# Third stage of a streaming encoder step: query projection by single heads, branch products in two PSUM halves

## The chip, the cores and the metric

One Trainium2 chip, eight cores, one program on all of them. Each core has a matrix engine (TensorE, PE in the profile; its weight loads are shown apart as PEld), VectorE (DVE), ScalarE (ACT), GpSimd (POOL) and SyncE (SP), which only issues DMAs. The metric is the device time in microseconds of the slowest core. The kernel before takes 1598.31 us (median of three runs, 1598.13 to 1617.46).

## The reference

A one-layer encoder step on 512 prompt tokens and 8 x 16 sample tokens, D_MODEL = 2048. What matters here is what follows attention:

```python
merged = sigmoid(ga) * (ya @ w_branch_fox) + sigmoid(gb) * (yb @ w_branch_band)
x = x + g1 * (merged @ w_out)
xf = rmsnorm(x, norm_ffn) * (1 + sc2) + sh2
# PEER: 8 heads, 128 x 128 product keys, 16 experts of each head
q = (xf @ w_query).reshape(T, 8, 2, 128)
s = einsum('thcd,hcnd->thcn', q, sub_keys)
s1, i1 = top_k(s[:, :, 0], 16);  s2, i2 = top_k(s[:, :, 1], 16)
top_s, top_c = top_k((s1[..., :, None] + s2[..., None, :]).reshape(T, 8, 256), 16)
e = take(i1, top_c // 16) * 128 + take(i2, top_c % 16)
h = gelu(einsum('thkd,td->thk', expert_u[e], xf))
x = x + g2 * einsum('thk,thkd->td', softmax(top_s) * h, expert_v[e])
```

Each token so needs 128 rows of `expert_u` and 128 rows of `expert_v`, each of 8 KB, chosen by the search.

## The kernel before

Each core owns 80 tokens: 16 sample tokens and one chunk of 64 prompt tokens. Stage one and two (`mix_stage`) are the adaptive modulation, the input projection and both attentions. The third stage is the first part of `final_stage` (L1020 on); the expert part ends it.

All weights come through one ring, `weight_raw`, of 8 buffers with one 512 KB tile (128 x 1024) each, in a fixed order (`plan`). SyncE issues tile n when tile n - 8 has been used up (`WeightStream.load`). In the third stage a tile is used by `whole_product` (L299) as two matmuls of 512 columns: the 80 tokens are the stationary operand, the weights move. A full f32 matmul shows as two PE records.

The third stage on TensorE runs in this order:

1. Branch products, 8 blocks of 512 columns, 4 tiles each: four of the fox branch, then four of the band branch. Each block takes one of two PSUM slots (`take_slot`: banks 0 and 1, or 2 and 3). VectorE multiplies it by the sigmoid gates (L1257, L1259) and adds (L1261) into `merged`.
2. `turn_own`: 16 transposes of `merged` (L1111), VectorE copies them to `mixed` (L1249), 16 feature chunks by 80 tokens. TensorE waits for all of it.
3. Output product with `w_out`, 4 blocks of 8 tiles. VectorE multiplies by the modulation and adds into `x_own` (L1269, L1271), ScalarE squares with a sum (L1199).
4. After the last block VectorE forms `gain` (L1273, 2048 wide), the mean, the root (ScalarE L1202), its reciprocal, then `x_norm` in two passes of four blocks (L1285, L1289). `turn_own` again, and the copies.
5. Query product, 4 blocks of 8 tiles, two heads each. Behind each block TensorE waits for ScalarE's copy (L1213), transposes (L1134), waits for the copy (L1215), multiplies by the keys (L1141), and goes on; ScalarE copies the scores (L1218). VectorE then searches the two heads (`retrieve`, L1303 to L1353): about 40 small operations, with a semaphore wait between dependent steps.
6. Two last modulation blocks (`w_ada`, 16 tiles, L236), then the transpose of the expert indices `found` (L1150). VectorE turns these into `expert_index`, and only then GpSimd issues the first gather.

SyncE's list also holds other loads between weight tiles: the first four blocks of `ada_rows` and `x_own` ahead of the output tiles (L1082, L1085), after 8 tiles of `w_out` the other ten blocks of `ada_rows` (1600 KB) and `norm_ffn` (640 KB, L1087), and `sub_keys` (1 MB) behind `w_out`.

The expert part gathers 80 tokens' rows of `expert_u`, then of `expert_v`, one indirect DMA of 1 MB each into a ring of 6 buffers.

## Time and profile before

| | |
|---|---|
| median of the runs | 1598.31 us |
| the profiled execution | 1596.21 us |
| its span, slowest core (core 2) | 1594.4 us |
| spans of the other cores | 1561.1 to 1591.1 us |
| PE, DVE, ACT, POOL busy | 88%, 36%, 17%, 20% |
| DMA | 437 MB, mean 274 GB/s |
| third stage, core 2 | 854.3 to 1076.3 us |
| expert part, core 2 | 1076.3 to 1594.4 us |

Times in the rows are microseconds from the start of the span of core 2. PE busy is time in which a matmul was in flight, whatever its speed; the granted clock (PEclk) is a share of 2.4 GHz.

### The profile page before, as it was taken

What the parts mean: (1) busy time and instruction counts of PE and PEld (TensorE: products, weight loads), DVE (VectorE), ACT (ScalarE), POOL (GpSimd) and SP (SyncE); (2) the same over time, 40 slices, a digit from 0 to 9 for tenths busy, and PEclk for the clock granted to TensorE, in tenths of its full rate; (3) what the DMA queues carried; (4) which work ended last, traced back from release to release, by engine and by line L of the source; (5) the groups of instructions that cost most, each with busy time, mean ns of one, the idle gap of its engine ahead of it and who ended that gap; (6) DMA issues with size and microseconds to landing.
All of it is one profiled execution on the core that took longest, in us unless ns stands there. A gap on an engine that the chain in (4) does not pass through costs nothing. (4 is left out here: it accounts for less than half of the span.)

```text
span 1594.4 us, 16696 instructions; the slowest of 8 cores (1561.1 to 1594.4 us)
## 1 busy us (share of the span) xinstructions
PE 1407.2 (88%) x6988; PEld 828.2 (52%) x6988; DVE 572.4 (36%) x933; ACT 267.6 (17%) x356; POOL 326.6 (20%) x242
## 2 busy tenths in 40 slices
PE   6799899999999989999978987986666667999997
PEld 4378755678777757688733332324444442222221
DVE  2344543233223323232342203686777773000002
ACT  2122323222222211222222000111111110000000
POOL 0234120212222212222201000003223332333230
PEclk9899988789999989999989998999999999999999
DMA  9998687567778765866679997779999999999995
GB/s 294 330 296 291 213 254 224 189 198 233 242 246 243 237 222 190 265 219 204 195 260 308 315 304 241 257 257 319 345 335 340 335 343 339 337 345 336 340 338 196
DMA packets 103003, 437.41 MB, mean 274 GB/s; under 512 B 15768, under 2 KB 16032, under 8 KB 81440
## 3 DMA queue, kind: packets, MB, share of 16 engines
q1 hardware_dynamic: 71424, 260.41, 51.3%
q0 software_dynamic: 23040, 167.78, 30.7%
q10 hardware_dynamic: 8464, 8.15, 1.7%
q8 instruction: 55, 0.90, 0.2%
q14 instruction: 20, 0.16, 0.0%
HBM read 430.72 MB, written 5.57 MB: 274 GB/s over the span
## 5 line engine op out<-in xcount | busy, mean ns | idle before, releaser
L181 POOL TENSOR_TENSOR weight_lo<-weight_raw,weight_hi 128x1024 fp32r<-128x1024 f32 x66 | 158.9, 2416 | 531.2 <-ACT weight_hi L170 531.2
L170 ACT ACTIVATE weight_hi<-weight_raw 128x1024 fp32r<-128x1024 f32 x162 | 171.5, 1059 | 541.9 <-PE psum L320 238.1
L1180 PE MATMUL psum<-expert_rows,group_weights 128*32 128x512 f32 x640 | 244.9, 600 | 6.0 <-DVE group_weights L1389 5.2
L1378 DVE CUSTOM_DVE_ANT_0 expert_rows<-expert_rows,psum 128x2048 f32<-128x2048 f32 x80 | 183.0, 2288 | 68.5 <-DMA expert_rows<-in_expert_u,expert_index 68.4
L1170 PE MATMUL psum<-token_hi,pick_token 128*128 128x512 f32 x320 | 134.2, 419 | 80.0 <-DVE hidden L1378 79.2
L181 DVE TENSOR_TENSOR weight_lo<-weight_raw,weight_hi 128x1024 fp32r<-128x1024 f32 x96 | 121.6, 1270 | 145.2 <-ACT weight_hi L170 145.0
L320 PE MATMUL psum<-xm_hi,weight_hi 128*128 128x264 f32 x800 | 169.8, 295 | 2.4 <-DVE value_or_pad L1004 1.2
L320 PE MATMUL psum<-xm_lo,weight_hi 128*128 128x264 f32 x800 | 167.2, 291 | 0.0
L320 PE MATMUL psum<-xm_hi,weight_lo 128*128 128x264 f32 x800 | 167.1, 291 | 0.0
L1180 PEld LDWEIGHTS psum<-expert_rows,group_weights 128*32 128x32 f32 x640 | 63.3, 110 | 187.1 <-issue 150.1
L1430 POOL DMA_INDIRECT expert_rows<-in_expert_u,expert_index x80 | 75.0, 938 | 380.3 <-DVE expert_index L1364 216.5
L236 PE MATMUL psum<-weight_raw,const_cond 128*32 128x512 f32 x768 | 133.1, 642 | 15.4 <-DMA weight_raw<-in_w_ada 15.4
L320 PEld LDWEIGHTS psum<-xm_hi,weight_hi 128*128 128x128 f32 x800 | 129.6, 197 | 8.6 <-issue 6.4
L320 PEld LDWEIGHTS psum<-xm_lo,weight_hi 128*128 128x128 f32 x800 | 129.1, 196 | 0.0
L320 PEld LDWEIGHTS psum<-xm_hi,weight_lo 128*128 128x128 f32 x800 | 128.8, 196 | 0.0
L1171 PE MATMUL psum<-token_lo,pick_token 128*128 128x512 f32 x320 | 125.7, 393 | 0.0
L1170 PEld LDWEIGHTS psum<-token_hi,pick_token 128*128 128x128 f32 x320 | 59.9, 187 | 124.9 <-DVE hidden L1378 112.5
L305 PE MATMUL psum<-weight_raw,mixed 128*80 128x512 f32 x256 | 114.5, 608 | 6.3 <-DMA weight_raw<-in_w_out 4.1
L1430 POOL DMA_INDIRECT expert_rows<-in_expert_v,expert_index x80 | 74.8, 935 | 173.9 <-PE psum L1180 157.7
L293 PE MATMUL psum<-weight_hi,xm_hi 128*80 128x512 f32 x192 | 81.1, 422 | 12.3 <-DVE weight_lo L181 9.2
L1394 DVE COPY weight_raw<-psum 128x512 f32<-128x512 f32 x4 | 2.5, 684 | 245.8 <-PE psum L1180 245.8
L305 PEld LDWEIGHTS psum<-weight_raw,mixed 128*80 128x80 f32 x256 | 38.9, 154 | 78.3 <-issue 70.0
(230 smaller groups left out, 1337.7 us busy)
## 6 DMA issues: line engine op xcount, KB each, us to landing
weight_raw<-in_w_ada SPq DMA_DIRECT2D x192, 512.0 KB, 8.3
weight_raw<-in_w_wide SPq DMA_DIRECT2D x96, 512.0 KB, 7.8
weight_raw<-in_w_kv SPq DMA_DIRECT2D x48, 512.0 KB, 7.0
weight_raw<-in_w_branch SPq DMA_DIRECT2D x32, 512.0 KB, 5.8
weight_raw<-in_w_out SPq DMA_DIRECT2D x32, 512.0 KB, 8.9
weight_raw<-in_w_peer_query SPq DMA_DIRECT2D x32, 512.0 KB, 5.0
weight_raw<-in_w_kv_first SPq DMA_DIRECT2D x16, 512.0 KB, 9.0
x_features<-in_x_features SPq DMA_DIRECT2D x4, 1056.0 KB, 12.3
```

Source lines behind the costliest of these rows:

```text
L170: act.activation(self.hi[j % SPLIT][:], self.raw[:, n % RAW], ACT.Copy).then_inc(self.rounded, 1)
L181: eng.tensor_tensor(self.lo[j % SPLIT][:], self.raw[:, n % RAW], self.hi[j % SPLIT][:].bitcast(F32), ALU.subtract).then_inc(self.divided[w ...
L236: mm = pe.matmul(bank[q * QUAD:(q + 1) * QUAD, :], self.cond_act[:, chunk, :], w[:, kk * WIDE:(kk + 1) * WIDE], start=(chunk < 4), stop=(c ...
L293: pe.matmul(out, x_hi(chunk), w_hi[:, at], start=(chunk == 0), stop=False, skip_group_check=True)
L305: mm = pe.matmul(out, x(chunk), w[:, kk * WIDE:(kk + 1) * WIDE], start=(chunk == 0), stop=(chunk == tiles * KPT - 1), skip_group_check=True)
L320: mm = pe.matmul(out[h][:, 0:HALF], w[:, at], x[:, chunk, h * HALF:(h + 1) * HALF], start=(chunk == 0 and j == 0), stop=(chunk == DC - 1 a ...
L1170: pe.matmul(out, one, x_hi[:, at], start=True, stop=False)
L1171: mm = pe.matmul(out, one, x_lo[:, at], start=False, stop=True)
L1180: mm = pe.matmul(c.bank(n)[g * QUAD:(g + 1) * QUAD, :], wide_w[:, t, :], rows[:, i % RING, n * WIDE:(n + 1) * WIDE], start=(t < GROUPS), s ...
L1378: dve.tensor_tensor_reduce(out=rows[:, t % RING, :], in0=rows[:, t % RING, :], in1=c.bank(4 * (t % 2), 4), scale=1.0, scalar=0.0, op0=ALU. ...
L1394: dve.tensor_copy(sums[:, at], c.bank(n)).then_inc(copied, 1)
L1430: pool.indirect_dma_start(out=rows[:, i % RING, :], out_offset=None, in_=table, in_offset=bass.IndirectOffsetOnAxis(ap=idx_t[:, t:t + 1], ...
```

## The change

Five edits, all in the third stage; the tiles of the first two stages, the order of loads and the expert part stay.

- The four fox blocks go to banks 4 to 7 and take no slot; only the four band blocks do.
- `merged` is transposed in two halves: the first behind the third band block, the second behind the fourth. The first output product starts when the first half is copied and waits for the second half in its middle (`second_half`).
- The norm: `gain` is formed after the first output block, each block's `x_own * gain` right after its `x_own`, and one operation per block then does both the multiply by the reciprocal root and the shift.
- The query product runs by heads: 8 blocks of 256 columns, 4 tiles each, four matmuls per tile, in banks 6 and 7 in turn. The transposes of head m - 1 stand behind the first tile of head m, its scores behind the third. `w_query` is laid out for this on the host (`head_tiles`).
- The search runs after each head, and the choice of the indices (`choose`) once for two heads, its two one-hot products side by side in two pieces of `cand`.

```diff
+HEAD = 2 * P
+HEAD_TILES = DC * HEAD // TILE
...
-def whole_product(ws, pe, out, x, tiles):
+def whole_product(ws, pe, out, x, tiles, second_half=None):
     for i in range(tiles):
+        if second_half and i == tiles // 2:
+            pe.wait_ge(*second_half)
         w = ws.next_whole(pe)
         for kk in range(KPT):
             chunk = i * KPT + kk
             mm = pe.matmul(out, x(chunk), w[:, kk * WIDE:(kk + 1) * WIDE], start=(chunk == 0),
                            stop=(chunk == tiles * KPT - 1), skip_group_check=True)
         mm.then_inc(ws.whole_used, 1)
-    ws.c.full_at.append((ws.whole_used, ws.used_whole))
+    return ws.whole_used, ws.used_whole
...
+        q_rows = merged[:, 0:2 * HEAD].rearrange("t (b n) -> t b n", n=HEAD)
+        q_t = sb("peer_q_t", [P, 2, 2, OWN])
...
+                for g in range(NBLK):
+                    fox_full.append(whole_product(ws, pe, c.bank(NBLK + g)[0:OWN, :], lambda i: y_t[:, 0, i, :], H // KPT))
+                ready = []
+                for g in range(NBLK):
                     a, _ = c.take_slot(pe)
-                    r = g // NBLK
-                    whole_product(ws, pe, a[0:OWN, :], lambda i: y_t[:, r, i, :], H // KPT)
-                def turn_own(src, blocks_ready=None):
-                    for half in range(2):
-                        slot = c.take_slot(pe)
-                        if blocks_ready:
-                            pe.wait_ge(blocks_ready, (half + 1) * NBLK // 2)
-                        for i in range(8):
-                            mm = pe.transpose(slot[i // 4][:, (i % 4) * OWN:(i % 4 + 1) * OWN],
-                                              src[:, (half * 8 + i) * P:(half * 8 + i + 1) * P], k["ident"][0:OWN, 0:OWN])
-                        mm.then_inc(c.out_ready, 1)
-                        c.count_fill()
-                pe.wait_ge(c.out_read, c.filled)
-                turn_own(merged)
-                pe.wait_ge(c.out_read, c.filled)
+                    c.full_at.append(whole_product(ws, pe, a[0:OWN, :], lambda i: y_t[:, 1, i, :], H // KPT))
+                    ready.append(c.filled)
+                    if g == 2:
+                        pe.wait_ge(c.out_read, ready[1])
+                        halves = [turn_half(merged, 0)]
+                pe.wait_ge(c.out_read, ready[3])
+                halves.append(turn_half(merged, 1))
                 for n in range(NBLK):
                     a, _ = c.take_slot(pe)
-                    whole_product(ws, pe, a[0:OWN, :], lambda i: mixed[:, i, :], WIDE_TILES)
-                turn_own(x_norm, sem["modulated"])
-                pe.wait_ge(c.out_read, c.filled)
+                    if n == 0:
+                        pe.wait_ge(c.out_read, halves[0])
+                    c.full_at.append(whole_product(ws, pe, a[0:OWN, :], lambda i: mixed[:, i, :], WIDE_TILES,
+                                                   (c.out_read, halves[1]) if n == 0 else None))
+                for half in range(2):
+                    pe.wait_ge(sem["modulated"], (half + 1) * NBLK // 2)
+                    halves[half] = turn_half(x_norm, half)
                 pe.wait_ge(keys_in, 16)
-                for n in range(NBLK):
+                def query_turn(m):
                     a, _ = c.take_slot(pe)
-                    whole_product(ws, pe, a[0:OWN, :], lambda i: mixed[:, i, :], WIDE_TILES)
-                    filled = c.filled
-                    a, _ = c.take_slot(pe)
-                    pe.wait_ge(c.out_read, filled)
-                    for i in range(4):
-                        mm = pe.transpose(a[:, i * OWN:(i + 1) * OWN], q_rows[:, n % 2, i * P:(i + 1) * P], k["ident"][0:OWN, 0:OWN])
+                    pe.wait_ge(query_in, m + 1)
+                    for i in range(2):
+                        mm = pe.transpose(a[:, i * OWN:(i + 1) * OWN], q_rows[:, m % 2, i * P:(i + 1) * P], k["ident"][0:OWN, 0:OWN])
                     mm.then_inc(c.out_ready, 1)
                     c.count_fill()
-                    filled = c.filled
+                def query_scores(m):
+                    turned = c.filled
                     a, _ = c.take_slot(pe)
-                    pe.wait_ge(c.out_read, filled)
-                    for i in range(4):
-                        mm = pe.matmul(a[0:OWN, i * P:(i + 1) * P], q_t[:, n % 2, i, :], keys[:, 4 * n + i, :], start=True, stop=True)
+                    pe.wait_ge(c.out_read, turned)
+                    for i in range(2):
+                        mm = pe.matmul(a[0:OWN, i * P:(i + 1) * P], q_t[:, m % 2, i, :], keys[:, 2 * m + i, :], start=True, stop=True)
                     mm.then_inc(c.out_ready, 1)
                     c.count_fill()
+                for m in range(H):
+                    if m >= 2:
+                        pe.wait_ge(query_in, m - 1)
+                    for i in range(HEAD_TILES):
+                        if m == 0 and i in (0, HEAD_TILES // 2):
+                            pe.wait_ge(c.out_read, halves[2 * i // HEAD_TILES])
+                        w = ws.next_whole(pe)
+                        for kk in range(TILE // HEAD):
+                            chunk = i * (TILE // HEAD) + kk
+                            mm = pe.matmul(c.bank(6 + m % 2)[0:OWN, 0:HEAD], mixed[:, chunk, :], w[:, kk * HEAD:(kk + 1) * HEAD],
+                                           start=(chunk == 0), stop=(chunk == DC - 1))
+                        mm.then_inc(ws.whole_used, 1)
+                        if m and i == 0:
+                            query_turn(m - 1)
+                        if m and i == 2:
+                            query_scores(m - 1)
+                    query_full.append((ws.whole_used, ws.used_whole))
+                query_turn(H - 1)
+                query_scores(H - 1)
...
+                for m in range(H):
+                    act.wait_ge(*query_full[m])
+                    act.activation(q_rows[:, m % 2, :], c.bank(6 + m % 2)[0:OWN, 0:HEAD], ACT.Copy).then_inc(query_in, 1)
+                    a = query_slot(act, m, 0)
+                    act.activation(q_t[:, m % 2], a[:, 0:2 * OWN].rearrange("p (i t) -> p i t", t=OWN),
                                    ACT.Copy).then_inc(c.out_read, 1)
-                    a = query_slot(act, n, 2)
-                    act.activation(score[:, 4 * n:4 * n + 4, :], a[0:OWN, :].rearrange("t (m k) -> t m k", k=NKEY),
+                    a = query_slot(act, m, 1)
+                    act.activation(score[:, 2 * m:2 * m + 2, :], a[0:OWN, 0:HEAD].rearrange("t (m k) -> t m k", k=NKEY),
                                    ACT.Copy).then_inc(c.out_read, 1)
-                    if n:
-                        exp_best(n - 1)
+                    if m % 2 == 0 and m:
+                        exp_best(m // 2 - 1)
...
+                    if n == 0:
+                        dve.scalar_tensor_tensor(out=gain, in0=ada_rows[:, scale_at], scalar=1.0, in1=gain,
+                                                 op0=ALU.add, op1=ALU.mult).then_inc(sem["scaled"], 1)
+                        dve.wait_ge(sem["scaled"], NBLK + 1)
+                    dve.wait_ge(sem["x2"], n + 1)
+                    dve.tensor_tensor(x_norm[:, at], x_own[:, at], gain[:, at], ALU.mult).then_inc(sem["raised"], 1)
...
-                for first in range(0, NBLK, 2):
-                    blocks = [slice(n * WIDE, (n + 1) * WIDE) for n in (first, first + 1)]
-                    for at in blocks:
-                        dve.scalar_tensor_tensor(out=x_norm[:, at], in0=x_own[:, at], scalar=col[:, 2:3], in1=gain[:, at],
-                                                 op0=ALU.mult, op1=ALU.mult).then_inc(sem["xn"], 1)
-                    for j, at in enumerate(blocks):
-                        dve.wait_ge(sem["xn"], 2 + first + j + 1)
-                        dve.tensor_tensor(x_norm[:, at], x_norm[:, at], ada_rows[:, D + at.start:D + at.stop],
-                                          ALU.add).then_inc(sem["modulated"], 1)
-                keep_turned()
+                dve.wait_ge(sem["raised"], NBLK)
+                for n in range(NBLK):
+                    at = slice(n * WIDE, (n + 1) * WIDE)
+                    dve.scalar_tensor_tensor(out=x_norm[:, at], in0=x_norm[:, at], scalar=col[:, 2:3], in1=ada_rows[:, D + at.start:D + at.stop],
+                                             op0=ALU.mult, op1=ALU.add).then_inc(sem["modulated"], 1)
+                for half in range(2):
+                    keep_turned(half)
...
+                def search(h):
+                    lists = [(h, s) for s in range(2)]
                     for h, s in lists:
                         op = dve.max(top[:, h, s, 0:8], score[:, 2 * h + s, :])
                     after(op)
@@ -1316,46 +1349,48 @@
                         op = dve.max(top[:, h, s, 8:16], rest[:, 2 * h + s, :])
                     after(op)
                     for h, s in lists:
-                        op = dve.max_index(top_at[:, h, s, 8:16], top[:, h, s, 8:16], rest[:, 2 * h + s, :])
-                    after(op)
+                        dve.max_index(top_at[:, h, s, 8:16], top[:, h, s, 8:16], rest[:, 2 * h + s, :])
+                    grid = [OWN, TOPK, TOPK]
+                    after(dve.tensor_tensor(cand[:, h], top[:, h, 0, :].unsqueeze(2).broadcast_to(grid),
+                                            top[:, h, 1, :].unsqueeze(1).broadcast_to(grid), ALU.add))
+                    flat = cand.rearrange("t h a b -> t h (a b)")
+                    crest = rest.rearrange("t (h c) n -> t h (c n)", c=2)
+                    after(dve.max(best[:, h, 0:8], flat[:, h, :]))
+                    dve.max_index(best_at[:, h, 0:8], best[:, h, 0:8], flat[:, h, :])
+                    after(dve.match_replace(crest[:, h, :], best[:, h, 0:8], flat[:, h, :], LOWEST))
+                    after(dve.max(best[:, h, 8:16], crest[:, h, :]))
+                    after(dve.max_index(best_at[:, h, 8:16], best[:, h, 8:16], crest[:, h, :]))
...
+                    onehot = [cand[:, hs], cand[:, (2 * n + 2) % H:(2 * n + 2) % H + 2]]
                     for s in range(2):
-                        after(dve.tensor_tensor(cand[:, hs], k["iota"][0:OWN, :].unsqueeze(1).unsqueeze(1).broadcast_to(grid),
-                                                rank[:, s, hs].unsqueeze(3).broadcast_to(grid), ALU.is_equal))
-                        after(dve.tensor_tensor(cand[:, hs], cand[:, hs], top_atf[:, hs, s, :].unsqueeze(2).broadcast_to(grid),
-                                                ALU.mult))
-                        after(dve.tensor_reduce(chosen[:, s, hs, :], cand[:, hs], AX.X, ALU.add))
-                for n in range(NBLK):
-                    c.emptied = first_query + 3 * (n + 1)
+                        op = dve.tensor_tensor(onehot[s], k["iota"][0:OWN, :].unsqueeze(1).unsqueeze(1).broadcast_to(grid),
+                                               rank[:, s, hs].unsqueeze(3).broadcast_to(grid), ALU.is_equal)
+                    after(op)
+                    for s in range(2):
+                        op = dve.tensor_tensor(onehot[s], onehot[s], top_atf[:, hs, s, :].unsqueeze(2).broadcast_to(grid), ALU.mult)
+                    after(op)
+                    for s in range(2):
+                        op = dve.tensor_reduce(chosen[:, s, hs, :], onehot[s], AX.X, ALU.add)
+                    after(op)
+                for m in range(H):
+                    c.emptied = first_query + 2 * (m + 1)
                     dve.wait_ge(c.out_read, c.emptied)
-                    retrieve(n)
+                    search(m)
+                    if m % 2:
+                        choose(m // 2)
...
+def head_tiles(w):
+    d, n = w.shape
+    kt = TILE // HEAD
+    return np.ascontiguousarray(w.reshape(d // P // kt, kt, P, n // HEAD, HEAD).transpose(3, 0, 2, 1, 4)).reshape(-1, P, TILE)
...
+        "w_out": wide_tiles(a["w_out"][0]), "w_peer_query": head_tiles(a["w_query"][0]),
```

TensorE, from the first branch product to the second query block, before (`mixer_out` is the attention output, `mixed` the turned rows, `expert_rows` holds `merged`, the gates, the scores and the keys in this stage):

```order
L305 MATMUL psum<-weight_raw,mixer_out 80x512 x64
L1111 MATMUL psum<-const_ident,expert_rows 128x80 x16
L305 MATMUL psum<-weight_raw,mixed 80x512 x64
L1111 MATMUL psum<-const_ident,x_norm 128x80 x16
L305 MATMUL psum<-weight_raw,mixed 80x512 x16
L1134 MATMUL psum<-const_ident,expert_rows 128x80 x4
L1141 MATMUL psum<-expert_rows,peer_q_t 80x128 x4
L305 MATMUL psum<-weight_raw,mixed 80x512 x16
```

The same stretch of TensorE after the change, to the transposes of the second head:

```order
L309 MATMUL psum<-weight_raw,mixer_out 80x512 x56
L1109 MATMUL psum<-const_ident,expert_rows 128x80 x8
L309 MATMUL psum<-weight_raw,mixer_out 80x512 x8
L1109 MATMUL psum<-const_ident,expert_rows 128x80 x8
L309 MATMUL psum<-weight_raw,mixed 80x512 x64
L1109 MATMUL psum<-const_ident,x_norm 128x80 x16
L1165 MATMUL psum<-weight_raw,mixed 80x256 x20
L1143 MATMUL psum<-const_ident,expert_rows 128x80 x2
L1165 MATMUL psum<-weight_raw,mixed 80x256 x8
L1152 MATMUL psum<-expert_rows,peer_q_t 80x128 x2
L1165 MATMUL psum<-weight_raw,mixed 80x256 x8
L1143 MATMUL psum<-const_ident,expert_rows 128x80 x2
```

Eight transposes moved in front of the last branch block, and a query block's transposes and scores now stand inside the next head's product instead of between two products.

VectorE, from the last output block to the search, before:

```order
L1269 TENSOR_TENSOR expert_rows<-psum,ada_rows 80x512
L1271 TENSOR_TENSOR x_own<-x_own,expert_rows 80x512
L1273 SCALAR_TENSOR_TENSOR expert_rows<-ada_rows,expert_rows 80x2048
L1276 TENSOR_REDUCE norm_cols<-norm_cols 80x1
L1278 TENSOR_SCALAR norm_cols<-norm_cols 80x1
L1280 RECIPROCAL norm_cols<-norm_cols 80x1
L1285 SCALAR_TENSOR_TENSOR x_norm<-x_own,norm_cols,expert_rows 80x512 x2
L1289 TENSOR_TENSOR x_norm<-x_norm,ada_rows 80x512 x2
L1285 SCALAR_TENSOR_TENSOR x_norm<-x_own,norm_cols,expert_rows 80x512 x2
L1289 TENSOR_TENSOR x_norm<-x_norm,ada_rows 80x512 x2
L1249 COPY mixed<-psum 128x320 x4
```

and after:

```order
L1304 TENSOR_TENSOR expert_rows<-psum,ada_rows 80x512
L1306 TENSOR_TENSOR x_own<-x_own,expert_rows 80x512
L1312 TENSOR_TENSOR x_norm<-x_own,expert_rows 80x512
L1314 TENSOR_REDUCE norm_cols<-norm_cols 80x1
L1316 TENSOR_SCALAR norm_cols<-norm_cols 80x1
L1318 RECIPROCAL norm_cols<-norm_cols 80x1
L1323 SCALAR_TENSOR_TENSOR x_norm<-x_norm,norm_cols,ada_rows 80x512 x4
L1279 COPY mixed<-psum 128x320 x4
```

The 2048 wide operation left this place (it stands behind the first output block), and eight operations on `x_norm` became one and four.

## Rows read from the trace of the kernel before

**Rows 1.** Chain that ended last, 840 to 1100 us: start, us, what.

```profile
...
912.32 0.70 DVE expert_rows L1259
...
914.59 1.69 DVE mixed L1249 x4
...
918.30 15.98 DMA weight_raw<-in_w_out
...
934.42 43.11 PE psum L305 x96
...
978.96 2.20 DVE expert_rows L1273
...
981.88 1.41 DVE x_norm L1285 x2
...
988.50 0.90 DVE mixed L1249 x2
...
989.45 15.79 PE psum L305 x32
...
1005.26 0.60 ACT expert_rows L1213
...
1008.16 13.75 PE psum L305 x32
...
1058.16 0.99 PE psum L236 x8
...
1063.64 10.74 DMA weight_raw<-in_w_ada
...
1075.48 0.23 PE psum L1150
```

**Rows 2.** Windows: us, busy by engine, granted clock, DMA share, GB/s.

```profile
...
912.00:934.00 22.00, 15.56 (x49) 5.89 (x48) 3.78 (x8) 0.00 (x0) 0.00 (x0) 1.00 1.02 279
935.00:938.50 3.50, 3.50 (x6) 1.00 (x5) 0.00 (x0) 0.40 (x2) 0.00 (x0) 0.52 1.02 406
...
983.00:993.00 10.00, 6.15 (x21) 3.33 (x22) 7.90 (x12) 1.91 (x1) 0.00 (x0) 0.50 0.00 2
1000.00:1056.00 56.00, 51.05 (x145) 19.39 (x144) 42.48 (x182) 7.10 (x13) 0.00 (x0) 1.00 0.78 263
1080.00:1590.00 510.00, 417.40 (x1288) 178.32 (x1288) 194.19 (x182) 36.64 (x89) 146.84 (x157) 0.99 0.96 329
```

**Rows 3.** Timeline of TensorE between two query blocks: start, us, [idle before <-releaser].

```profile
...
1006.00 0.47 PE L1134 MATMUL psum<-const_ident,expert_rows 80*128 80x80 f32 x4 [0.77 <-ACT expert_rows L1213]
1007.09 1.07 PE L1141 MATMUL psum<-expert_rows,peer_q_t 128*80 128x128 f32 x8 [0.62 <-ACT peer_q_t L1215]
1008.00 13.90 PE L305 MATMUL psum<-weight_raw,mixed 128*80 128x512 f32 x32
```

**Rows 4.** Timeline of SyncE: the second load of ada_rows.

```profile
...
912.68 0.43 SPq L1082 DMA_DIRECT2D ada_rows<-ada_tokens  x1
```

**Rows 5.** DMA issues, 905 to 935 us: KB each, median us to landing.

```profile
...
weight_raw<-in_w_out SPq DMA_DIRECT2D x13, 512.0 KB, 14.6
ada_rows<-ada_tokens SPq DMA_DIRECT2D x1, 1600.0 KB, 17.4
```

**Rows 6.** Timeline of the weight loads, one of an output product.

```profile
...
976.50 0.15 PEld L305 LDWEIGHTS psum<-weight_raw,mixed 128*80 128x80 f32 x1 [0.28 <-issue]
```

**Rows 7.** Timeline of VectorE in the search of one block.

```profile
...
1008.83 0.87 DVE L1309 MAX8 top_keys<-expert_rows 80x8 f32<-80x128 f32 x4 [17.24 <-ACT expert_rows L1218]
...
1009.81 0.28 DVE L1312 FIND_INDEX8 top_keys_at<-top_keys,expert_rows 80x8 uint32<-80x128 f32 x1
1010.01 0.07 DVE L1313 MATCH_VALUE_LOAD expert_rows<-top_keys,expert_rows 80x8 f32 x1
...
1018.92 0.14 DVE L1339 COPY best_of_all<-best 80x2 f32<-80x2 f32 x1
...
1025.56 0.87 DVE L1309 MAX8 top_keys<-expert_rows 80x8 f32<-80x128 f32 x4 [1.62 <-ACT expert_rows L1218]
```

91 lines of the change are left out of this document (37 added, 54 removed).

## The prediction

> **What bounds the kernel now.** I read the page first, then the chain of waits of the third stage [rows 1], windows of clock and DMA, and the timelines of TensorE and VectorE. The expert part is bound by its gathers: over 510 us the DMA share is 0.96 [rows 2]. It starts when the expert indices are there, and they come out of the third stage, so each microsecond by which `found` is turned earlier should come off the whole. The index transpose stands at 1075.48 [rows 1]. So I follow what leads to it.
>
> In the third stage the chain runs almost wholly over TensorE [rows 1]: branch products to 912.3, a turn, a wait of 15.98 us for a `w_out` tile that was issued at 918.30 and holds the next block until 934.4, 96 output records (43.11 us, to 977.53), the norm on VectorE, the query blocks from 989.45 to 1058.16, and 16 `w_ada` tiles that DMA brings (10.74 us for the last).
>
> **Branch products and first turn.** Before, 912.3 to 916.3: 0.70 twice for multiply and add, the transposes, and 1.69 us of copies [rows 1]. Now eight transposes lie in front of the last branch block (about 0.65 us, an estimate from the 0.47 of four [rows 3]) and eight behind it (0.8 with their end), and the copies lie under the output product, which needs only the first half. The first output tile starts at about 912.3 + 0.65 + 1.4 + 0.8 = 915.2, 1.15 us earlier. That gain should not live. The ninth tile waits behind the second `ada_rows` load (issued at 912.68 [rows 4], 1600 KB, 17.4 us to landing) and `norm_ffn`; a `w_out` tile takes 14.6 us in this stretch [rows 5], and DMA is at a share of 1.02 from 912 to 934 [rows 2]. The bytes ahead of that tile are the same and DMA never rests, so it lands at about 934.3 again. Eight tiles last 13.8 us, so TensorE waited 934.4 - 916.3 - 13.8 = 4.3 us and now waits 5.4. Term: 0. Bounds: -1.15 (the queue moves up with the issue) and +0.65 (the loads are issued behind a branch block that ends 0.65 later). Fox banks 4 to 7 and the slots take away no wait that a row shows: 0.
>
> **The norm.** Before, 977.53 to 989.45, 11.9 us. `gain` (2.20 us [rows 1]) goes to the first output block, where VectorE idles; the price without that cover would be those 2.20 us. The new multiply per block (0.7) lies beside ScalarE's square of it (a ScalarE copy of that width takes 0.60 [rows 1], the sum's read-out a little more), so the reduce can start at 977.5 + 1.4 + 0.85 = 979.8 instead of 981.16. From there to 981.88, 0.7 us for reduce, root and reciprocal [rows 1], stays: 980.5. Then one operation per block instead of two, at 1.41 us for two with the end of the second [rows 1]: four in 2.7 instead of eight in 5.1 us, to 983.2. The second half's eight transposes (0.8 us at full clock, 1.3 if the clock is at half) end at 984.1 to 984.6; the copies of the first half (0.90 us [rows 1]) end at 984.2, those of the second lie under the first two query tiles. I take 984.65, as the clock was down in this hole: 0.50 from 983 to 993 [rows 2], after TensorE had stopped at 977.5; the shorter stop before 934.4 was also followed by a low stretch (0.52 from 935 to 938.5 [rows 2]). So the first query product still pays the 1.9 us by which 15.79 exceeds 13.90 [rows 1, 3]. Term: -4.8; bounds -5.3 and -4.0.
>
> **The query product.** Before, 68.7 us: 15.8 + 3 x 13.75 = 57.0 of product and four gaps of 2.9 (1005.24 to 1008.16 [rows 1]). The columns are the same, but 256 records of 256 columns stand for 128 of 512. A record of 512 takes 13.75 / 32 = 0.430 us [rows 1]; I take half, 0.215, so 57.0 again. The bound is what an added weight load could cost: 0.15 us if it were not hidden [rows 6]. The score matmuls speak against that: eight records of 128 columns, each with its load, take 1008.00 - 1007.09 = 0.91 us, or 0.114 each [rows 3], where a quarter of 0.430 is 0.108. A load that hides under 128 columns hides under 256. So +0, bound +128 x 0.15 = +19.2.
>
> Within the products now stand, seven times, two transposes (half of 0.47) and four score records (4 x 0.114) [rows 3]: 0.7 each, 4.9 us. ScalarE's copies (0.60 at 512 columns [rows 1]) have one tile (1.72 us) for the queries and two for the turned ones, so TensorE should not wait. Behind the last head the gap remains with half the work: 2.0 of the 2.9 us. Together 57.0 + 4.9 + 2.0 = 63.9, against 68.7. I round the gain down, since the clock may rise later than before. Term: -4.7; bounds -5.2 and +14.5. DMA can feed this: its share was 0.78 [rows 2].
>
> By the Trainium skill, "TensorE: Matmul & The Clock Gate", sections on LDWEIGHTS and "The mechanism", a load takes its columns over 1.2 in ns (67 for 80) and runs beside a matmul only in another row group; all loads here use all rows, so by that rule 128 more cost an estimated 8.5 us, and the time would be about 1597. The 0.114 us of the rows speak for the hidden load.
>
> **The last modulation tiles.** TensorE goes from the scores of the last head to 16 tiles; the first eight lie in the ring, the rest is issued as they are used and lands at DMA's pace. Start to index transpose stays at 1075.48 - 1058.16 = 17.3 us [rows 1]: term 0. TensorE so reaches the index transpose at 1075.5 - 4.8 - 4.7 = 1066.0.
>
> **The search, beside it.** Before, 15.1 us per two heads: 10.1 of search (1008.83 to 1018.92) and 5.0 of choosing, then 1.62 idle until the next scores [rows 7]. By single heads, eight more dependent waits per pair: a following operation starts 0.20 us behind one of 0.28 [rows 7], a waiting one about 0.31, so 0.11 each, +0.9; three waits fewer in the choice, -0.3. 15.7 per pair, against 2 x (6.95 + 0.7) = 15.3 for TensorE. So the search becomes a queue that never rests. Scores of head 0 come at 984.65 + 1.9 + 6.95 + 1.75 + 0.25 + 3.5 + 0.9 = 999.9, those of head 1 at 1007.5; from there 5.5 + 4.8 + 3 x 15.7 + 0.3 = 57.7 us, and `found` is ready at 1065.2, 0.8 before TensorE is. ScalarE's exponentials wait for the choice (head 6 the closest, about 0.5 us spare) and then only ScalarE's next copy is behind them, due 1.6 us later. Nothing is added, but the next bound is 0.8 us away.
>
> **Sum.** -4.8 - 4.7 = -9.5 us. The profiled execution took 1596.21 us, its span 1594.4, so about 1586.7 for one like it; the median of the runs is 2.1 higher, 1598.31, which gives 1588.8.
>
> **The rivals.**
> - The search ends last. If a dependent wait costs 0.25 instead of 0.11, a pair costs 16.8 and `found` comes 3.9 us later, 3.1 behind TensorE: 1591.9; up to 1595 if the smaller operations do not shrink with their width. For it speaks the thin margin; against it that the waits shown are that short.
> - The wait for the ninth output tile moves up with its issue: 1587.6, lower still if the clock does not fall in the shorter holes (1585.7). Against it speaks the DMA share.
> - Slower than before: the added weight loads are not hidden. It decides from 9.5 / 128 = 0.074 us per added record; at 0.15 the time is 1608. Against it speaks the 0.114 us of a 128 column record.
> - The change does what it says, but the end does not move: the eight cores share memory, and if the gathers were held by that and not by their start, 1598. Against it: the gathers wait for the index alone, and no other work of the core lies in that part.
>
> **How the numbers follow.** Likeliest course 0.66, at 1588.8, its own range 1585 to 1592. Search last 0.13. Earlier tile or better clock 0.10. Exposed loads 0.06. End not moved 0.05. The range goes from 1583 (the earlier tile, less the 2.1 us between profile and median) to 1596 (the search at its worst, and a little scatter); it leaves out the exposed loads, the unmoved end and some noise. A measurement of this kernel tells about 2% (32 us) from no change. Faster by that much would need all the holes of this chain to vanish (4.0 + 4.3 + 11.9 + 4 x 2.9 = 31.8): 0.01. Slower by that needs each added record to cost over 0.32 us: 0.01. The rest is the same: 0.98.
>
> **What would show it.** A gap before the second output block of about 5.4 us, with the block after it starting at 934 to 935; the first 256 column record at about 984.7; 32 such records in 6.9 us; no idle TensorE at the transposes between heads; the last modulation tiles from about 1049; `found` and the last tile within 1 to 2 us of each other near 1066, and the first gather at 1066.8 instead of 1076.3. A record of 256 columns above 0.29 us, a first gather before 1063 or after 1072, or gathers that take longer than before would make the prediction wrong.

## The result, and the profile after

The changed kernel takes 1589.96 us (median of 20 runs) beside 1599.38 us for the kernel before (20 runs), a ratio of 0.9943 with a 95% interval of 0.9923 to 0.9962: 9.1 us less, between 6.1 and 12.3. The ratio leaves out executions in which the cores of one die ran slower at a lower clock than the others, so it is not quite that of the two medians. Its profiled execution took 1584.51 us with a span of 1582.7 us, slowest core 0.

The chain that ended last (start, us, what) answers to [rows 1]; its base differs, as core 0 reached the third stage at 849.54 and core 2 of the kernel before at 854.30:

```profile
...
908.14 0.70 DVE expert_rows L1291
...
910.38 1.73 PE psum L309 x4
...
912.13 17.80 DMA weight_raw<-in_w_out
...
930.06 43.99 PE psum L309 x96
...
975.52 0.73 ACT expert_rows L1230 x2
...
977.08 1.42 DVE x_norm L1323 x2
...
978.54 2.65 PE psum L1109 x16
981.20 9.61 PE psum L1165 x40
990.81 0.14 PE psum L1143 x2
990.95 3.46 PE psum L1165 x16
994.40 0.44 PE psum L1152 x4
...
1041.52 0.39 ACT expert_rows L1244
...
1043.49 1.00 PE psum L238 x8
...
1049.38 11.05 DMA weight_raw<-in_w_ada
...
1061.52 0.23 PE psum L1181
```

The copies of the turned rows are gone between 908 and 910, and the output product starts at 910.38. But the ninth output tile, issued at 912.13, takes 17.80 us and holds TensorE until 930.06. The norm runs from 974.07 to 981.20. From there to 1041.50 the chain is TensorE alone: transposes (0.14) and scores (0.44) stand inside the products, and 16 records, half of a head, take 3.46 us.

Windows after (us, busy by engine, granted clock, DMA share, GB/s), beside [rows 2]:

```profile
...
912.00:934.00 22.00, 16.05 (x34) 5.35 (x33) 4.26 (x4) 0.72 (x2) 0.00 (x0) 0.87 1.02 273
...
980.00:982.00 2.00, 2.00 (x11) 1.66 (x12) 1.56 (x4) 1.82 (x1) 0.00 (x0) 0.50 0.02 8
...
987.00:1040.00 53.00, 53.00 (x270) 38.01 (x269) 40.70 (x174) 8.77 (x24) 0.00 (x0) 1.00 0.83 281
1070.00:1580.00 510.00, 414.37 (x1272) 175.63 (x1272) 195.07 (x182) 36.20 (x88) 144.22 (x154) 0.99 0.96 327
```

From 912 to 934 the DMA share is 1.02 as before. From 980 to 982 the clock is at half (1.2 GHz), with the last transposes and the first query records in it; from 987 on it is at full speed, with TensorE busy for 53.00 of 53 us, where in [rows 2] it was busy for 51.05 of 56. The expert part is at the same DMA share of 0.96.

VectorE's timeline after (search; in [rows 7] two heads took 15.1 us):

```profile
...
995.29 0.48 DVE L1342 MAX8 top_keys<-expert_rows 80x8 f32<-80x128 f32 x2 [10.97 <-ACT expert_rows L1249]
...
1002.84 0.48 DVE L1342 MAX8 top_keys<-expert_rows 80x8 f32<-80x128 f32 x2 [2.06 <-ACT expert_rows L1249]
...
1013.12 0.48 DVE L1342 MAX8 top_keys<-expert_rows 80x8 f32<-80x128 f32 x2
...
1028.95 0.48 DVE L1342 MAX8 top_keys<-expert_rows 80x8 f32<-80x128 f32 x2
...
1060.58 0.29 DVE L1394 SCALAR_TENSOR_TENSOR found<-found 80x128 f32<-80x128 f32 x1
```

The search of head 1 starts at 1002.84. Then it never rests: one pair of heads from 1013.12 to 1028.95, 15.83 us. `found` is ready at 1060.87 (1060.58 + 0.29). TensorE's timeline at the first turn and at the end:

```profile
...
899.34 0.72 PE L1109 MATMUL psum<-const_ident,expert_rows 80*128 80x80 f32 x8
901.01 7.09 PE L309 MATMUL psum<-weight_raw,mixer_out 128*80 128x512 f32 x16 [0.95 <-DVE expert_rows L1293]
909.61 0.77 PE L1109 MATMUL psum<-const_ident,expert_rows 80*128 80x80 f32 x8 [1.50 <-DVE expert_rows L1293]
...
1050.37 3.06 PE L238 MATMUL psum<-weight_raw,const_cond 128*32 128x512 f32 x8 [2.19 <-DMA weight_raw<-in_w_ada]
...
1061.45 0.29 PE L1181 MATMUL psum<-const_ident,found 80*128 80x80 f32 x1
```

The first half's transposes start at 899.34 and the last branch block at 901.01, 1.67 us later: the transposes take one slot, and the other, which this block needs, comes free only with the multiply-add of the block before it (L1293), for which TensorE stood 0.95 us. On all eight cores this is 1.66 or 1.67 us. At the end core 0 reaches the index transpose at 1061.45, 0.6 us behind VectorE. On the way it stood for 2.19 us for a tile, and the next eight records took 3.06 us. Other cores show another end. On core 4:

```profile
...
1035.79 0.29 PE L1181 MATMUL psum<-const_ident,found 80*128 80x80 f32 x1 [0.85 <-DVE found L1394]
```

On four of the eight cores (1, 4, 5 and 6) the index transpose starts 0.06 us after `found` is ready: there the search ends last, and TensorE stood idle for 0.38, 0.85, 0.01 and 0.79 us, or 0.25 us in the mean of all eight. In the kernel before only core 7 waited there, for 0.07 us.

One trace is one core of one execution. So I read the same stretches on all eight cores of every trace, from TensorE's timeline: branch (first branch record to last), turn (to the first output record), output (to the end of its product), norm (to the first query record), query (to the first `w_ada` record), last tiles (to the index transpose), expert (to the end of the core's span). Medians of eight cores, us; the sum is the median of the cores' own sums:

| kernel | branch | turn | output | norm | query | last tiles | sum | expert |
|---|---|---|---|---|---|---|---|---|
| before | 56.7 | 4.05 | 61.6 | 12.1 | 68.6 | 17.2 | 220.1 | 518.8 |
| before, second trace | 56.8 | 4.05 | 65.3 | 12.1 | 68.6 | 17.5 | 223.7 | 521.9 |
| after | 57.6 | 2.11 | 63.3 | 7.10 | 62.6 | 17.7 | 210.4 | 520.0 |
| norm as before | 58.6 | 2.12 | 63.7 | 10.8 | 63.0 | 17.5 | 215.2 | 521.0 |
| query and search as before | 57.9 | 2.12 | 65.1 | 7.16 | 68.0 | 17.2 | 217.8 | 522.0 |
| branch and turn as before | 56.7 | 4.05 | 63.0 | 7.10 | 63.1 | 17.5 | 211.1 | 520.6 |
| search by pairs | 58.6 | 2.12 | 63.8 | 7.10 | 68.6 | 18.1 | 215.8 | 521.0 |
| same, exponentials last | 58.5 | 2.11 | 64.5 | 7.10 | 63.6 | 20.3 | 216.3 | 526.5 |
| 128 column records | 58.6 | 2.12 | 63.8 | 7.10 | 64.2 | 17.5 | 212.8 | 522.6 |
| loads deferred | 58.5 | 2.11 | 56.8 | 7.10 | 62.9 | 17.6 | 205.0 | 520.7 |
| same, second trace | 58.0 | 2.11 | 58.4 | 7.10 | 63.6 | 17.6 | 206.2 | 526.6 |
| deferred, 4 idle matmuls | 58.0 | 2.12 | 57.4 | 6.82 | 63.1 | 17.7 | 205.6 | 521.1 |
| deferred, 5 and 1 | 58.8 | 2.11 | 57.0 | 6.82 | 61.5 | 17.5 | 205.5 | 527.0 |
| same, second trace | 58.9 | 2.12 | 57.9 | 6.82 | 61.45 | 17.6 | 204.7 | 521.5 |

Turn and norm agree within 0.1 us on all eight cores of a trace. Branch and output do not: in the kernel before they run from 55.3 to 58.0 and from 57.8 to 64.2 us. The query stretch splits by how long the clock stays low: in the changed kernel it is 62.4 to 62.6 us on five cores and 63.6 to 63.9 on three. The runs were made on several chips, and the expert part differs between them (519 to 523 us, or about 527), so it is compared within one chip.

### The profile page after: what moved, and what is told of

Its sections match the earlier page's. It is cut to its first block and busy times, and to the rows that moved or that the text cites. A ratio compares the mean times of both kernels' runs of the same rounds, so it can differ in the third digit from the quotient of the medians.

```text
span 1582.7 us, 16983 instructions; the slowest of 8 cores (1555.0 to 1582.7 us)
## 1 busy us (share of the span) xinstructions
PE 1408.0 (89%) x7116; PEld 848.0 (54%) x7116; DVE 585.2 (37%) x937; ACT 269.6 (17%) x368; POOL 327.9 (21%) x242
## 5 line engine op out<-in xcount | busy, mean ns | idle before, releaser
L183 DVE TENSOR_TENSOR weight_lo<-weight_raw,weight_hi 128x1024 fp32r<-128x1024 f32 x96 | 129.0, 1348 | 133.6 <-ACT weight_hi L172 133.3
L1211 PEld LDWEIGHTS psum<-expert_rows,group_weights 128*32 128x32 f32 x640 | 63.5, 110 | 188.3 <-issue 151.7
L238 PE MATMUL psum<-weight_raw,const_cond 128*32 128x512 f32 x768 | 136.9, 667 | 13.0 <-DMA weight_raw<-in_w_ada 12.5
L324 PEld LDWEIGHTS psum<-xm_hi,weight_hi 128*128 128x128 f32 x800 | 125.8, 191 | 8.6 <-issue 6.4
L324 PEld LDWEIGHTS psum<-xm_lo,weight_hi 128*128 128x128 f32 x800 | 125.5, 190 | 0.0
L324 PEld LDWEIGHTS psum<-xm_hi,weight_lo 128*128 128x128 f32 x800 | 125.1, 190 | 0.0
L297 PE MATMUL psum<-weight_hi,xm_lo 128*80 128x512 f32 x192 | 77.2, 402 | 0.0
L296 PE MATMUL psum<-weight_lo,xm_hi 128*80 128x512 f32 x192 | 76.9, 401 | 0.0
## 6 DMA issues: line engine op xcount, KB each, us to landing
x_features<-in_x_features SPq DMA_DIRECT2D x4, 1056.0 KB, 12.3
```

What stands on the lines that cost most here:

```text
L183: eng.tensor_tensor(self.lo[j % SPLIT][:], self.raw[:, n % RAW], self.hi[j % SPLIT][:].bitcast(F32), ALU.subtract).then_inc(self.divided[w ...
L238: mm = pe.matmul(bank[q * QUAD:(q + 1) * QUAD, :], self.cond_act[:, chunk, :], w[:, kk * WIDE:(kk + 1) * WIDE], start=(chunk < 4), stop=(c ...
L297: mm = pe.matmul(out, x_lo(chunk), w_hi[:, at], start=False, stop=(chunk == tiles * KPT - 1), skip_group_check=True)
L324: mm = pe.matmul(out[h][:, 0:HALF], w[:, at], x[:, chunk, h * HALF:(h + 1) * HALF], start=(chunk == 0 and j == 0), stop=(chunk == DC - 1 a ...
L1211: mm = pe.matmul(c.bank(n)[g * QUAD:(g + 1) * QUAD, :], wide_w[:, t, :], rows[:, i % RING, n * WIDE:(n + 1) * WIDE], start=(t < GROUPS), s ...
```

## The experiments

Whole times scatter by more than single terms: the intervals of five rounds are about 0.4 to 0.5% wide on each side, 6 to 8 us. So the times carry only the sums, and the stretches carry the terms.

**The norm alone undone.** 

```diff
-                    dve.tensor_tensor(x_norm[:, at], x_own[:, at], gain[:, at], ALU.mult).then_inc(sem["raised"], 1)
...
+                        dve.scalar_tensor_tensor(out=x_norm[:, at], in0=x_own[:, at], scalar=col[:, 2:3], in1=gain[:, at],
+                                                 op0=ALU.mult, op1=ALU.mult).then_inc(sem["xn"], 1)
```

> The changed kernel, with only the norm as it was before: gain after the last output block, two operations per block. Theory (each hole on the chain counts by itself): the stretch from the last output product to the first query product grows from 7.1 us to the 12.1 us of before on every core, all other stretches stay, and the time is 5.0 us above the changed kernel, about 4 us below the kernel before. Rival (the norm was hidden behind the search or the last modulation tiles, which lie close behind): the stretch grows but the index transpose comes less than 2 us later.

The norm stretch is 10.8 us, not 12.1, because the first query tile still starts on the first half's copy, which this kernel keeps. Query and last tiles behind it take 80.5 us beside 80.3, so nothing of the 3.7 us is given back before the indices. The branch stretch, which this edit does not touch, is 1.0 us longer, within its scatter. So of the 5.0 us of this hole 3.7 are the norm's operations and 1.3 the start on half of the rows. Time against the kernel before: 0.9979 (0.993 to 1.0028).

**The query product and the search undone.**

```diff
...
-                            mm = pe.matmul(c.bank(6 + m % 2)[0:OWN, 0:HEAD], mixed[:, chunk, :], w[:, kk * HEAD:(kk + 1) * HEAD],
...
+                    c.full_at.append(whole_product(ws, pe, a[0:OWN, :], lambda i: mixed[:, i, :], WIDE_TILES,
```

> The changed kernel, with the query product again by 4 blocks of 512 columns, waits between them, and the search by two heads. Theory: query start to first modulation tile grows from 62.6 us to 66.7 to 68.6 us (68.6 if the whole gain of 6.0 us comes from the hidden transposes and copies, 66.7 if part of it is a shorter stretch at the low clock because TensorE stands still for 4.5 instead of 7.1 us before it); the time is about 4 to 6 us above the changed kernel. Rival (the search by single heads is what lets the end move): the index transpose then comes later than the last modulation tile allows, by more than 1 us beyond the growth of the query stretch.

The query stretch is 68.0 us in the median: 5.4 of the 6.0 us come back with the edit. The other 0.6 may be a low clock that is shorter behind a shorter stop, but that is not shown: five cores have 67.8 to 68.0 us, three 69.0 to 69.3, and the mean of all eight is 68.4, beside 68.6 and 68.9 in the two traces of before. Cores with the same length of low clock differ by 5.4 to 5.5 us between this kernel and the changed one. The last stretch does not grow. Time: 0.9948 (0.9907 to 0.999), which does not set it apart from the changed kernel.

**The branch blocks and the turn undone.**

```diff
-                    fox_full.append(whole_product(ws, pe, c.bank(NBLK + g)[0:OWN, :], lambda i: y_t[:, 0, i, :], H // KPT))
...
+                for g in range(2 * NBLK):
                     a, _ = c.take_slot(pe)
```

> The changed kernel, with the branch blocks all in slots and merged turned in one piece behind them. Theory (the gain of 1.2 to 1.9 us in the turn is lost in the wait for the ninth output tile, which DMA brings at its own time): turn grows from 2.1 to 4.0 us on every core, the output stretch shrinks from 63.3 to about 61.6 us, the branch stretch shrinks by 0.65, and the time stays within 1 us of the changed kernel. Rival (the tile comes as early as it is asked for): the output stretch stays at 63.3 and the time grows by about 1.2 us.

The turn is 4.05 us again and the branch stretch 56.7, as before. Turn and branch together are 60.7 us here, 60.8 in both traces of before, and 59.7 to 61.0 in the kernels with the edit. So the edit gains far less than 1.15 us even ahead of the output product: 1.94 in the turn, less the 1.67 in front of the last branch block, is 0.27. The output stretch stays at 63.0 us, not at the 61.6 that I expected, but it cannot carry a verdict. The wait for the ninth tile, averaged over eight cores, is 3.9 and 6.7 us in the two traces of before, 4.8 here, 5.7 in the changed kernel and 5.2 to 7.0 in those that keep its order of loads. Whether the edit lengthens this wait stays open. Time: 0.9966 (0.9919 to 1.0013).

**The loads taken from ahead of the ninth tile.**

```diff
-                for first, last in ((0, NBLK), (NBLK, early)):
...
+                for j, n in enumerate((8, 9, 10, 11, -1, 4, 5, 6, 7)):
+                    ws.load(sp, branch + RAW + 2 * j)
+                    if n < 0:
+                        sp.dma_start(gain, inp["norm_ffn"].broadcast_to([OWN, D])).then_inc(gain_rows_in, 16)
+                    else:
+                        ada_load(n, n + 1, scale_in if n >= 8 else shift_in)
```

> The changed kernel, with the second load of ada_rows (1600 KB) and norm_ffn (640 KB) no longer in one piece ahead of the ninth output tile, but in pieces of 160 KB (and norm_ffn whole) behind every second output tile, the last two blocks behind 16 query tiles; gain is formed after the third output block. The outputs are the same. Theory (the ninth tile waits for these bytes): the output stretch falls from 63.3 us towards 56 us (32 tiles at 1.72 us and a short low clock), the rest stays, the time is 4 to 7 us below the changed kernel. Rival (DMA as a whole is the bound up to the end of the output product, wherever the bytes stand): the waits only spread over the output blocks, and the time changes by less than 2 us.

TensorE's timeline of core 0 with it:

```profile
...
894.77 26.77 PE L309 MATMUL psum<-weight_raw,mixed 128*80 128x512 f32 x62
922.10 7.68 PE L309 MATMUL psum<-weight_raw,mixed 128*80 128x512 f32 x16 [0.56 <-DMA weight_raw<-in_w_out]
930.03 3.73 PE L309 MATMUL psum<-weight_raw,mixed 128*80 128x512 f32 x8 [0.25 <-DMA weight_raw<-in_w_out]
934.06 17.47 PE L309 MATMUL psum<-weight_raw,mixed 128*80 128x512 f32 x40 [0.29 <-DMA weight_raw<-in_w_out]
956.04 2.65 PE L1117 MATMUL psum<-const_ident,x_norm 80*128 80x80 f32 x16 [4.51 <-DVE x_norm L1336]
958.49 9.82 PE L1173 MATMUL psum<-weight_raw,mixed 128*80 128x256 f32 x40
```

On core 0 the output product now runs with stops of 0.56, 0.25 and 0.29 us instead of one of about 6, and the clock is 1.00 throughout it. On other cores the longest stop is up to 1.99 us (2.99 in the second trace). The stretch is 56.8 us, 6.5 less than the changed kernel's; 128 records of 0.43 us alone would be 55. So DMA as a whole was not the bound: 2.24 MB in one piece were. A second set, timed against the kernel before:

> The kernel with the deferred loads once more, for its time against the kernel before: 9 us for the five edits and 6.5 us for the loads, a ratio of 0.990, between 0.988 and 0.992; stretches as in its first run (output 56.8 us). If the shorter third stage were given back by the gathers, the expert part would be over 523 us instead of 520.7.

Times: 0.9925 (0.9873 to 0.9977) and 0.9888 (0.9836 to 0.9941). In the second trace the output stretch is 58.4 us, 4.9 less than the changed kernel's. Its expert part is 526.6 us, which by my expectation would mean that the gathers give the gain back. But a kernel without the deferral has 526.5 on the same chip (search by pairs, exponentials last), and one with it 521.5 on another: the length goes with the chip and not with the edit.

**The search by pairs.** The product by heads stays.

```diff
+                    c.emptied = first_query + 4 * (n + 1)
                     dve.wait_ge(c.out_read, c.emptied)
-                    search(m)
-                    if m % 2:
-                        choose(m // 2)
+                    retrieve(n)
```

> The changed kernel, with the query product by heads but the search again by two heads. Theory (the search is a queue of its own, close behind TensorE: 15.1 us per pair if made by two heads, starting at the scores of head 1): query stretch 62.6 us as in the changed kernel, the indices come about 2 us later than the last modulation tile, so the last stretch grows from 17.7 to 19.5 to 20 us. Rival (the search lies wholly beside the products and tiles, whichever way it is cut): the last stretch stays at 17.7 us.

This went neither way. The last stretch grew by 0.4 only, but the query stretch went back to 68.6 us in the median. That is the figure of the five cores with the longer low clock (68.6 to 68.9); the three others have 66.7 to 66.8. Compared with the kernel that has both undone, at the same length of low clock, the product by heads alone gains about 0.6 us on cores with the long one and 1.0 on cores with the short one. The other 4.4 to 5 us need the search by heads too. ScalarE's timeline of core 0, then TensorE's row at the same place:

```profile
...
1002.96 0.38 ACT L1249 ACTIVATE expert_rows<-psum 80x256 f32<-80x256 f32 x1 [3.59 <-PE psum L1152]
1006.69 0.23 ACT L1240 ACTIVATE best<-best 80x32 f32<-80x32 f32 x1 [3.34 <-DVE best L1379]
1006.82 0.36 ACT L1244 ACTIVATE expert_rows<-psum 80x256 f32<-80x256 f32 x1
```

```profile
...
1007.33 0.33 PE L1143 MATMUL psum<-const_ident,expert_rows 80*128 80x80 f32 x2 [0.95 <-ACT expert_rows L1244]
```

ScalarE had finished its copy at 1003.3 and waited 3.34 us for VectorE's shifted scores (L1379) with its exponential. The copy of the next head's queries (L1244) stands behind that exponential, came 1.4 us late, and TensorE waited 0.95 us for it (2.67 us at the last head). To see whether this was all:

```diff
-                    if m % 2 == 0 and m:
-                        exp_best(m // 2 - 1)
-                exp_best(NBLK - 1)
+                for n in range(NBLK):
+                    exp_best(n)
```

> The kernel with the product by heads and the search by two heads, with ScalarE's four exponentials moved behind all its copies. Theory (the 6 us that the product lost with this search came through ScalarE: its exponential waits for the search and holds back the copy of the next head's queries): the query stretch falls from 68.6 back to 62.6 us; the indices are then late, at the pace of the search alone, and the last stretch grows from 17.7 to 19.5 to 21 us. Rival (VectorE's search itself holds TensorE, by a slot or a shared port): the query stretch stays near 68.6 us.

The query stretch is 63.6 us in the median, 63.5 to 63.9 on five cores and 62.5 to 62.6 on three, as with the search by heads. The last stretch is 20.3 us on every core, and the index transpose waits for `found` on all eight. Both came as expected: ScalarE's queue carried the search's delay to TensorE. Without that delay the search itself ends last and brings the indices 2.6 us later than in the changed kernel.

**Records of 128 columns.** This kernel's sums are wrong, which I did not foresee. The likely reason, which no run tests by itself, is that the first matmul of the second half resets the sums begun for the first: half of the columns would then lack the part of the first feature chunk, and other experts be chosen. The amount of work is the same.

```diff
+                            for part_at in range(2):
+                                mm = pe.matmul(c.bank(6 + m % 2)[0:OWN, part_at * P:(part_at + 1) * P], mixed[:, chunk, :],
```

> The changed kernel, with each query matmul of 256 columns made as two of 128, so 512 records with 512 weight loads instead of 256; the same sums. Theory (a load hides under 128 columns): 0.11 us per record, query stretch 62.6 to 65 us. Rival (a load of 80 columns costs 0.067 us beside the matmul, by the rule in the Trainium skill, TensorE: Matmul and The Clock Gate, on LDWEIGHTS): 256 more loads make the stretch 17 us longer; with 0.15 us each, the length of a load in the trace, 38 us longer.

```profile
...
979.51 3.66 PE L1166 MATMUL psum<-weight_raw,mixed 128*80 128x128 f32 x32
983.00 0.60 PE L1152 MATMUL psum<-expert_rows,peer_q_t 128*80 128x128 f32 x4
```

32 records from 979.51 to 983.00, where the scores start: 0.109 us each, where 16 of 256 columns took 3.46 us (0.216 each). The whole stretch is 1.6 us longer for 256 more loads, and some of that is clock. The Trainium skill, "TensorE: Matmul & The Clock Gate", section "The mechanism", has a load pulled ahead of matmuls in flight when it goes to another row group or to the background weight buffer, and in a list further down only when the row group differs. The rows agree with the first and not with the second: loads of all rows are hidden under 128 columns, at 0.109 us per record.

**The stop before the query product filled.** First four idle matmuls:

```diff
+                for i in range(4):
+                    pe.matmul(c.bank(4)[0:OWN, :], y_t[:, 1, 0, :], busy, start=True, stop=True)
```

> The kernel with the deferred loads, and 4 idle matmuls of 512 columns (8 records, 3.4 us, into a free bank that nobody reads) behind the last output product, so that TensorE stands still for 1.1 instead of 4.5 us before the turn of the normed rows. Theory (the slow transposes and the slow first query product come from the clock that falls after the stop): the transposes take 1.6 instead of 2.65 us and the first 40 query records 8.7 instead of 9.8 us, so the norm stretch falls from 7.1 to about 6.5 us and the query stretch from 62.7 to about 61.6 us; 1.5 to 2 us less than with the deferred loads alone. Rival (the chip counts something else, or the idle matmuls cost as much as they save): both stretches stay.

```profile
...
964.98 3.60 PE L1144 MATMUL psum<-mixer_out 128*80 128x512 f32 x8
969.65 0.77 PE L1117 MATMUL psum<-const_ident,x_norm 80*128 80x80 f32 x8 [1.07 <-DVE x_norm L1339]
970.97 0.77 PE L1117 MATMUL psum<-const_ident,x_norm 80*128 80x80 f32 x8 [0.55 <-DVE x_norm L1339]
971.82 10.52 PE L1176 MATMUL psum<-weight_raw,mixed 128*80 128x256 f32 x40
```

The transposes are at full speed (0.77 us for eight instead of 2.65 for sixteen), but the query stretch stays at 63.1 us in the median, and on core 0 40 query records take 10.52 us. The clock fell only later: it was 1.00 up to 972 and 0.51 from 972 to 974. So a fall followed stops of 1.07 and 0.55 us with transposes between them, on six of the eight cores (62.8 to 63.1 us). On the two others the same stops left the clock at 1.00 and the stretch at 61.45 us. Time: 0.9916 (0.9879 to 0.9953). Then five, and a short one between the halves:

> As with 4 idle matmuls, but 5 of them (4.3 us) and one of 256 columns between the two halves of the transposes, so that TensorE never stands for over 0.5 us between the output product and the query product. Theory (the clock fell at the thin stretch of short stops and transposes): it stays at 2.4 GHz, and the first 40 query records take 8.7 instead of 10.5 us. Rival (the transposes themselves, or anything but long matmuls, let it fall): 10 us again.

```profile
...
955.37 4.46 PE L1144 MATMUL psum<-mixer_out 128*80 128x512 f32 x10
960.04 0.77 PE L1117 MATMUL psum<-const_ident,x_norm 80*128 80x80 f32 x8 [0.21 <-DVE x_norm L1341]
960.65 0.60 PE L1149 MATMUL psum<-mixer_out 128*80 128x256 f32 x2
961.36 0.78 PE L1117 MATMUL psum<-const_ident,x_norm 80*128 80x80 f32 x8
962.21 8.83 PE L1178 MATMUL psum<-weight_raw,mixed 128*80 128x256 f32 x40
```

40 records in 8.83 us, granted clock 1.00 throughout, and a query stretch of 61.45 us on all eight cores, where the others spread over 1.5 us. So the low clock was the cause of that spread and of about 1 to 2.5 us. Timed:

> The kernel with deferred loads and the stops filled by 5 and 1 idle matmuls, timed against the kernel before. From the stretches: 218.9 to 220 us from the first branch product to the indices before, 205.5 here, so about 15 us less in all, a ratio of 0.990 or somewhat below, with an interval that lies under 1. Rival (the higher clock or denser third stage is given back in the expert part): 0.995.

0.9913 (0.9866 to 0.996), with a median of 1579.31 us against 1599.27 for the kernel before on that chip. The interval sets it apart from the kernel before, but not from the changed one, nor from the one with deferred loads alone (0.9888 and 0.9925). The stretches say -4.9 us against the changed kernel, and 204.7 and 205.5 us beside 205.0 and 206.2 with deferred loads alone. The 1.3 us of the clock do not stand out in these sums, as branch and output scatter by more.

**The kernel before once more.**

> The kernel before, unchanged, for a second set of stretches over eight cores beside the changed one's. Theory: branch 56 to 58.5, turn 4.05, output 58 to 65, norm 12.1, query 68.6, last tiles 17.2 us. The expert part took 518.8 us in the first trace of before and 520.0 in that of the changed kernel: if this is scatter, it is about 520 here; if the changed third stage slows the gathers, it is 518.8 again.

Its expert part takes 521.9 us, beside 521.0, 521.1 and 522.6 for three kernels with the change on the same chip: nothing shows that the change slows the gathers, and the 1.2 us between the first two traces are taken as scatter. Its output stretch is 65.3 us where the first trace of the same kernel has 61.6.

## Why the prediction was right, and where it was not

The time came out close to the forecast, 1589.96 for 1588.8 us. By its steps:

- **Turn.** The gain of 1.15 us ahead of the output product was wrong. The step put the first half's transposes at 0.65 us and said that the slots take away no wait; in fact these transposes and the wait for a slot take 1.67 us, and 0.27 us are gained. The term of 0 stands all the same, since 0.27 us is below the scatter of the ninth tile's wait. The cause of that wait, the loads ahead of it on the queue, is shown by the deferred loads; that it swallows what the turn gains is not shown.
- **Norm.** Forecast 4.8, measured 5.0 (12.1 to 7.1) on every core.
- **Query product.** The mis-sized term: forecast 4.7 with a bound of 5.2, measured 6.0 us. Two parts of it were too dear. The low clock was taken over whole (1.9 us). Against the 61.45 us without it, it cost 0.9 to 1.2 us on five cores, which set the median, and 2.1 to 2.4 on three. That the shorter stop before it is the reason is not shown. And a turn and scores inside the product cost 0.58 us per head (0.14 + 0.44 in the chain), not 0.7: 0.8 us over seven heads. The tail behind the last head was 1.99 of the forecast 2.0.
- **Added weight loads.** The rival in which they are not hidden is refuted: 0.216 us per record of 256 columns, 0.109 of 128.
- **Last tiles.** Forecast 0, measured +0.5 (17.2 to 17.7). The second trace of before has 17.5, so part of this is scatter. The other part is the wait for `found`, 0.25 us in the mean.
- **Search.** 15.83 us per pair for 15.7. On core 0 `found` is 0.6 us ahead of TensorE for 0.8, but on four of the eight cores it ends last. So the rival in which the search ends last came true on half of the cores, at a price of at most 0.85 us. And the step treated the cut of the search as a cost of 0.6 us and no more. The experiments show that most of the query term rests on it: with the search by pairs the product by heads gains about 1 us at most of the 5.4, since ScalarE's exponentials hold back the next copy. I had looked at that queue only for the order as changed, where I put 0.5 us to spare.
- **The sum.** -9.5 us forecast, -9.7 in the sum of the stretches. The errors (-1.3 in the query, -0.2 in the norm, +0.5 in the last tiles, +0.7 from branch to output) nearly cancel, which is why the total is closer than its parts. That it is this close is partly luck: with the second trace of before the same sum gives -13.3 us, as the output stretches of the two traces differ by 3.7. The ratio of the times allows -6.1 to -12.3.

## What to carry to other kernels

Follow the queue behind each wait across engines: here a VectorE step delayed ScalarE's exponential, that delayed the copy behind it, and TensorE stood still, so two edits that look independent are worth 5.4 us together and the product's alone about 1 us at most. Work that is moved ahead of a block needs a buffer there: count the wait for it, which left 0.27 of 1.94 us. Loads of 2.24 MB in front of a weight tile cost 4.9 and 6.5 us by two traces; spread between the tiles they left stops of at most 0.56 us on core 0 and 3 us on any. When whole times scatter by 0.5%, the same stretch on all cores of a trace measures a 1 us edit, if nothing in it waits for DMA: norm and turn agree within 0.1 us, while output differs by 6 us between cores and 4 between traces. And read the end of the chain on every core: the slowest one showed 0.6 us to spare where four others had none.

## What the runs showed of the hardware

- The granted clock fell to half even after stops of 1.07 and 0.55 us, where only transposes stood between them, on six of eight cores; on two it stayed at 1.00 after the same stops. On core 0 the fall came after TensorE had resumed: 1.00 up to 972, 0.51 from 972 to 974. Filling the stops kept it at full speed on all eight cores.
- Sums over 256 columns of a bank, started as two halves of 128, came out wrong (relative error 0.60 and 0.62 in two outputs); that the second start resets the first sum is not tested by itself.
- The expert part took 519 to 523 us on most chips and about 527 us on one (three kernels), for the same gathers.
